# Two blocks of an expert's inner columns at a time: 2-tile by 1024-column weight units and one set of PSUM banks

**Trace summary.** How to read it: one execution, slowest core, us unless ns; L and a number is a source line. 1 busy time by engine, 2 the same in 40 slices (tenths; PEclk the granted TensorE clock), 3 DMA queues, 4 the chain that set the end, 5 groups by cost and what they waited for, 6 DMA issues and landing times.

```text
span 1456.6 us, 19642 instructions
## 1 busy us (share of the span) xinstructions
PE 1413.7 (97%) x7326; PEld 1197.0 (82%) x7326; DVE 1128.6 (77%) x875; ACT 947.5 (65%) x768; POOL 61.5 (4%) x86
## 2 busy tenths in 40 slices
PE   7999999999998899999999999999999999999996
PEld 5987999988886777888888888888888888888875
DVE  5554555446556699998888888888889888888997
ACT  4465443434555576777777777777777777777774
POOL 0011000000001000000000000000000000001000
PEclk9999999999999899999999999999999999999999
DMA  9733555556443699999999999999999999999991
GB/s 359 292 116 116 191 185 174 191 187 230 154 137 114 240 359 355 373 385 383 377 383 378 386 372 375 388 368 384 386 360 390 383 371 384 377 380 377 395 394 70
DMA packets 197018, 445.00 MB, mean 306 GB/s; under 512 B 7120, under 2 KB 30672, under 8 KB 196704
## 3 DMA queue, kind: packets, MB, share of 16 engines
q1 hardware_dynamic: 192304, 425.75, 79.9%
q0 software_dynamic: 4656, 18.45, 3.4%
HBM read 438.41 MB, written 5.77 MB: 305 GB/s over the span
## 4 chain that ended last, share of the span: by engine, by line
PE 89%; DVE 7%; ACT 3%; issue 1%; DMA 0%; POOL 0%; DVEq 0%; SPq 0%; ACTq 0%
PE ps L594 28%; PE ps L596 28%; PE ps L595 28%; DVE w_lo L1653 2%; PE ps L936 2%; ACT w_hi L1204 1%; DVE ps L1417 1%; DVE x_tok L1442 1%; DVE x_tok L1428 0%; PE ps L891 0%; PE ps L873 0%; ACT w_hi L1034 0%; DMA raw<-w_in 0%; PE ps L681 0%; DVE w_lo L1298 0%
## 5 line engine op out<-in xcount | busy, mean ns | idle before, releaser
L1653 DVE TENSOR_TENSOR w_lo<-raw,w_hi 128x2048 fp32r<-128x2048 f32 x333 | 762.0, 2291 | 99.7 <-ACT w_hi L1204 98.7
L1204 ACT ACTIVATE w_hi<-raw 128x2048 fp32r<-128x2048 f32 x333 | 639.1, 1920 | 223.2 <-PE ps L596 223.2
L594 PE MATMUL ps<-w_hi,g_hi 128*128 128x512 f32 x896 | 354.3, 395 | 0.0
L596 PE MATMUL ps<-w_lo,g_hi 128*128 128x512 f32 x896 | 349.7, 390 | 0.0
L595 PE MATMUL ps<-w_hi,g_lo 128*128 128x512 f32 x896 | 349.3, 390 | 0.0
L1298 DVE TENSOR_TENSOR w_lo<-raw,w_hi 128x2048 fp32r<-128x2048 f32 x69 | 157.9, 2291 | 141.7 <-ACT w_hi L1034 141.7
L1034 ACT ACTIVATE w_hi<-raw 128x2048 fp32r<-128x2048 f32 x69 | 132.0, 1912 | 101.4 <-PE ps L596 95.7
L596 PEld LDWEIGHTS ps<-w_lo,g_hi 128*128 128x128 f32 x896 | 168.2, 188 | 35.8
L594 PEld LDWEIGHTS ps<-w_hi,g_hi 128*128 128x128 f32 x896 | 168.4, 188 | 35.1 <-issue 2.1
L595 PEld LDWEIGHTS ps<-w_hi,g_lo 128*128 128x128 f32 x896 | 168.5, 188 | 33.3
L594 PE MATMUL ps<-w_hi,mT_hi 128*128 128x512 f32 x448 | 176.7, 394 | 2.4 <-DVE w_lo L1653 2.4
(11 more groups left out here) (266 smaller groups left out, 1228.7 us busy)
## 6 DMA issues: line engine op xcount, KB each, us to landing
raw<-e_gate SPq DMA_DIRECT2D x112, 1024.0 KB, 6.7
raw<-e_up SPq DMA_DIRECT2D x112, 1024.0 KB, 6.9
raw<-e_down SPq DMA_DIRECT2D x112, 1024.0 KB, 6.6
raw<-w_in SPq DMA_DIRECT2D x13, 1024.0 KB, 15.4
raw<-w_qkv SPq DMA_DIRECT2D x12, 1024.0 KB, 5.0
raw<-w_gate SPq DMA_DIRECT2D x11, 1024.0 KB, 5.2
raw<-w_up SPq DMA_DIRECT2D x11, 1024.0 KB, 5.2
raw<-w_down SPq DMA_DIRECT2D x11, 1024.0 KB, 4.9
```

The lines of the kernel that those rows point to most:

```text
L594: pe.matmul(o, a_hi, b_hi, start=first, stop=False, skip_group_check=True)
L596: return pe.matmul(o, a_hi, b_lo, start=False, stop=last, skip_group_check=True)
L1204: act.activation(w_hi[:, u % SPLIT, :], raw[:, u % RAW, :], ACT.Copy).then_inc(hi_ready, 1)
L1653: dve.tensor_tensor(w_lo[:, u % SPLIT, :], raw[:, u % RAW, :], w_hi[:, u % SPLIT, :].bitcast(F32), ALU.subtract).then_inc(lo_ready, 1)
```

**Old kernel.**

- median of 3 runs: 1455.77 us (1455.65 to 1458.19)
- the profiled execution: 1458.62 us, span 1456.6 us
- TensorE busy: 1413.7 us, 97%
- VectorE busy: 1128.6 us, 77%
- ScalarE busy: 947.5 us, 65%
- DMA: 445.00 MB, mean 306 GB/s; 376 to 387 GB/s in 100 us stretches of the experts
- chain that ended last: PE 89%, DVE 7%, ACT 3%
- L1204 ACT `w_hi<-raw`, one: 1920 ns
- L1653 DVE `w_lo<-raw,w_hi`, one: 2291 ns

**Computes.**

```python
for e in range(N_EXPERTS):
    h = jax.nn.silu(xt @ w_gate[e]) * (xt @ w_up[e])     # 1024 -> 3584
    y = y + combine[:, e:e + 1] * (h @ w_down[e])        # 3584 -> 1024
```

**Change tried.** The 7 blocks are taken in groups of 2, 2, 2 and 1. In a pair a gate or up unit holds 2 tiles of rows x 1024 columns (of the single block, 4 tiles x 512 columns as before), so a pair has four gate units, then four up units. Gate goes to banks 0 and 1 and up to banks 2 and 3 in every group. Silu runs for both blocks behind the last gate unit, the product for both behind the last up unit, the turns inside the gate units of the next group, and the down units of a group follow the up units of the next one. The order of an item is G4 U4, G4 U4 D4, G4 U4 D4, G2 U2 D4, D2, against G2 U2, six times G2 U2 D2, D2. The side work hangs on every sixth unit. The count of units, matmuls and bytes stays.

```diff
+GROUPS = tuple((b, min(2, E_BLOCKS - b)) for b in range(0, E_BLOCKS, 2))
...
-    for b in range(E_BLOCKS + 1):
-        if b < E_BLOCKS:
-            units += [("gate", b, 0), ("gate", b, 1), ("up", b, 0), ("up", b, 1)]
-        if b >= 1:
-            units += [("down", b - 1, 0), ("down", b - 1, 1)]
-    return units
+    for g, (b, n) in enumerate(GROUPS):
+        units += [("gate", g, q) for q in range(2 * n)]
+        units += [("up", g, q) for q in range(2 * n)]
+        if g >= 1:
+            units += [("down", g - 1, q) for q in range(2 * GROUPS[g - 1][1])]
+    return units + [("down", len(GROUPS) - 1, q) for q in range(2 * GROUPS[-1][1])]
...
-                for j, (kind, b, half) in enumerate(units):
+                for j, (kind, g, q) in enumerate(units):
                     u = U_MOE + j
                     free(item * ITEM_UNITS + u)
+                    b, n = GROUPS[g]
                     if kind == "down":
-                        src = e_down[e, b * 512 + half * 256:b * 512 + (half + 1) * 256, :]
-                        n = D
+                        n = 2
+                        src = e_down[e, b * 512 + q * 256:b * 512 + (q + 1) * 256, :]
                     else:
                         w = e_gate if kind == "gate" else e_up
-                        src = w[e, half * 512:(half + 1) * 512, b * 512:(b + 1) * 512]
-                        n = 512
-                    sp.dma_start(raw_slot(u, n), src.rearrange("(k p) n -> p k n", p=P)).then_inc(
+                        k = 2 * P * 2 // n
+                        src = w[e, q * k:(q + 1) * k, b * 512:(b + n) * 512]
+                    sp.dma_start(raw_slot(u, n * 512), src.rearrange("(k p) n -> p k n", p=P)).then_inc(
...
-                def first_product(j, b, g):
-
-                    for k2 in range(2):
-                        u = j + k2
-                        unit_ready(u)
-                        hi, lo = hi_slot(U_MOE + u, 512), lo_slot(U_MOE + u, 512)
-                        if b == 0 and g == 0:
-                            pe.wait_ge(g_lo_ready, item * 2 + (k2 + 1))
-                        for kk in range(4):
-                            k = 4 * k2 + kk
-                            m = mm3(bank(2 * (b % 2) + g), (g_hi[:, k, :], g_lo[:, k, :]),
-                                    (hi[:, kk, :], lo[:, kk, :]), k == 0, k == KC - 1)
-                        m.then_inc(unit_used, 1)
+                def first_product(j, b0, n, q):
+
+                    unit_ready(j)
+                    hi, lo = hi_slot(U_MOE + j, n * 512), lo_slot(U_MOE + j, n * 512)
+                    for kk in range(4 // n):
+                        k = q * (4 // n) + kk
+                        for h in range(n):
+                            c = slice(h * 512, (h + 1) * 512)
+                            m = mm3(bank(b0 + h), (g_hi[:, k, :], g_lo[:, k, :]), (hi[:, kk, c], lo[:, kk, c]),
+                                    k == 0, k == KC - 1)
+                    m.then_inc(unit_used, 1)
...
-                j = 0
-                for b in range(E_BLOCKS):
-                    if b < 2:
-
-                        if not first:
-                            pe.wait_ge(m_prod, blocks)
-                    else:
-                        pe.wait_ge(m_prod, blocks + (b - 1))
-                    first_product(j, b, 0)
-                    if b >= 1:
-                        turn(b - 1)
...
-                    first_product(j + 2, b, 1)
-                    j += 4
...
+                for j, (kind, g, q) in enumerate(units):
+                    b, n = GROUPS[g]
+                    if j % 6 == 0:
+                        between(j // 6)
+                    if kind == "gate":
+                        if q == 0 and not (first and g == 0):
+                            pe.wait_ge(m_silu, blocks + b)
+                        if g == 0 and q % 2 == 0:
+                            pe.wait_ge(g_lo_ready, item * 2 + (q // 2 + 1))
+                        first_product(j, 0, n, q)
+                        if g >= 1 and (q + 1) % n == 0:
+                            turn(b - 2 + (q + 1) // n - 1)
+                    elif kind == "up":
+                        if q == 0 and not (first and g == 0):
+                            pe.wait_ge(m_prod, blocks + b)
+                        first_product(j, 2, n, q)
+                    else:
+                        if q % 2 == 0:
+                            pe.wait_ge(mT_lo_ready, blocks + (b + q // 2 + 1))
+                        if g == 0 and q == 0 and not placed:
                             output_copied()
-                        second_product(j, b - 1, 0)
-                        if b == E_BLOCKS - 1:
-                            turn(b)
-                        second_product(j + 1, b - 1, 1)
-                        j += 2
-                pe.wait_ge(mT_lo_ready, blocks + E_BLOCKS)
-                second_product(j, E_BLOCKS - 1, 0)
-                if by_row:
-                    turn_tokens(item)
-                second_product(j + 1, E_BLOCKS - 1, 1)
+                        if j == ITEM_UNITS - 1 and by_row:
+                            turn_tokens(item)
+                        second_product(j, b + q // 2, q % 2)
+                        if g == len(GROUPS) - 2 and q == 1:
+                            turn(E_BLOCKS - 1)
...
-                    item_round(item, j + 1 + SPLIT)
-                    act.wait_ge(unit_used, base + (j + 2))
-                    if b == 0 and not first:
-                        act.wait_ge(m_prod, blocks - 1)
-                    elif b >= 2:
-                        act.wait_ge(m_prod, blocks + (b - 1))
-                    act.activation(m_g[:, b % 2, :], bank(2 * (b % 2)), ACT.Silu).then_inc(m_silu, 1)
-                    if b >= 1:
-                        hidden_hi(item, b - 1)
...
+                    if kind == "gate" and q == 2 * n - 1:
+
+                        act.wait_ge(unit_used, base + (j + 1))
+                        if not (first and g == 0):
+                            act.wait_ge(m_prod, blocks + b)
+                        for h in range(n):
+                            act.activation(m_g[:, h, :], bank(h), ACT.Silu).then_inc(m_silu, 1)
+                    if kind == "gate" and g >= 1 and (q + 1) % n == 0:
+                        hidden_hi(item, b - 2 + (q + 1) // n - 1)
+                    if kind == "down" and g == len(GROUPS) - 2 and q == 1:
+                        hidden_hi(item, E_BLOCKS - 1)
...
+                for j, (kind, g, q) in enumerate(units):
+                    b, n = GROUPS[g]
+                    if kind == "up" and q == 2 * n - 1:
+
+                        dve.wait_ge(unit_used, base + (j + 1))
+                        for h in range(n):
+                            dve.wait_ge(m_silu, blocks + (b + h + 1))
+                            dve.tensor_tensor(m_h[:, h, :], m_g[:, h, :], bank(2 + h), ALU.mult).then_inc(m_prod, 1)
+                    if j + SPLIT < ITEM_UNITS:
+                        item_rest(item, j + SPLIT)
+                    if j == 0 and placed:
                         output_lo(item - 1)
-                    item_rest(item, j + 1 + SPLIT)
...
-                    item_rest(item, j + 2 + SPLIT)
-                    dve.wait_ge(m_silu, blocks + (b + 1))
-                    dve.wait_ge(unit_used, base + (j + 4))
-                    dve.tensor_tensor(m_h[:, b % 2, :], m_g[:, b % 2, :], bank(2 * (b % 2) + 1),
-                                      ALU.mult).then_inc(m_prod, 1)
-                    item_rest(item, j + 3 + SPLIT)
...
+                    if kind == "gate" and g >= 1 and (q + 1) % n == 0:
+                        hidden_lo(item, b - 2 + (q + 1) // n - 1)
+                    if kind == "down" and g == len(GROUPS) - 2 and q == 1:
+                        hidden_lo(item, E_BLOCKS - 1)
...
+                    if j % 6 == 0 and j > 0:
+                        between(item, j // 6, first, by_row, placed)
```

More of the change, by code:

```diff
@@ L956, in output_copied, with between @@
                         pe.wait_ge(y_copied, item * 2)
-                j = 0
-                for b in range(E_BLOCKS):
-                    if b < 2:
-                        if not first:
-                            pe.wait_ge(m_prod, blocks)
-                    else:
-                        pe.wait_ge(m_prod, blocks + (b - 1))
-                    first_product(j, b, 0)
-                    if b >= 1:
-                        turn(b - 1)
-                    if 1 <= b <= 4 and placed:
-                        if b == 1:
+                def between(s):
+                    if 1 <= s <= 4 and placed:
+                        if s == 1:
                             output_copied()
-                        pe.wait_ge(y_added, item * 4 + (b - 4 * N_EXP))
-                        scatter(item, b - 1, bank(7))
-                    if b == 3 and by_row:
+                        pe.wait_ge(y_added, item * 4 + (s - 4 * N_EXP))
```

(96 more changed lines are left out.)

**After the run.** The kernel now needs 1.3% more time.

The changed kernel takes 1476.02 us (median of 4 runs, 1474.28 to 1478.05) against 1456.02 us (median of 4, 1455.65 to 1458.19) for the kernel before. The ratio is 1.0134, 95% interval 1.0121 to 1.0147: about 20 us slower. The profiled execution has a span of 1476.3 us (1456.6 before). TensorE is busy 1418.8 us (1413.7 before), and the number of matmuls is the same, 7326. 445.00 MB are moved as before, in 147866 packets instead of 197018, and over the whole span the loads of gate, up and down weights land in a median of 7.3, 7.0 and 7.4 us (6.7, 6.9 and 6.6 before).

The account below looks back on a forecast made before the run. TensorE was taken to bound the experts, 336 units at 2.72 us, about 914 us, unchanged; 0 to 0.5 us in a few places, in sum about 0.5 us, was allowed for VectorE's pairs. Forecast 1456.3 us, range 1454.3 to 1460.0.

Parts of the forecast that it names:

- The way to slower that was named: In the experts, each of 24 pairs meets other side work: TensorE waits 12 us in all, 1468 us; chance of slower 0.20.
- one set of banks costs no wait: Gate and up banks: Silu reads gate during four up units (10.9 us), up is read during the next four gate units.
- a block still has one turn through it: Bank 6 in the experts: each block keeps one turn through it; no wait or size was given for it.
- TensorE sets the time: In the experts TensorE is always busy; a unit starts every 2.72 us, so 336 units take about 914 us.
- no matmul was removed: In the experts the change removes no matmul; a unit is still 12 products of 512 columns.
- The wider rows: Weight loads in the experts: same bytes in longer rows, which may help transfers but are not what ends last; no size.
- Two products in a row: VectorE in the experts: some 1.2 us of slack takes up a pair, costing about 0.5 us in sum.
- the residues of the weights: Needed 5.44 us after a slot comes free; rounding and subtraction take 4.2 us, leaving some 1.2 us of slack.
- The delay: VectorE's chain of subtractions: one product delays it by about 0.4 us, made good in two units; two by about 1.0.

**Why the prediction was wrong.**

The prediction was 1456.3 us, range 1454.3 to 1460.0, with 0.20 for slower. The kernel took 1476.02 us, outside the range. The way to slower that was named, VectorE's paired products making TensorE wait 0.5 us at each of 24 pairs, did not happen.

**The main cause.** In each of the eight items the transposes of the sixth block's hidden values (its turn) wait for PSUM bank 6, which the turn of the fifth block filled one unit (2.72 us) earlier and which ScalarE and VectorE had not yet read out. The eight waits sum to 15.9 us. With the sixth block's turn (and its copy and residue) moved one unit later and nothing else changed the kernel took 1454.59 us, with it written to bank 7 1454.58 us, and with the bank's readers put ahead of the weight work 1455.16 us. With 16 more turns set one unit behind another there were 24 waits (45.8 us) and the kernel took 1515.61 us.

**The step that failed.** The prediction said that one set of banks costs no wait. It checked banks 0 to 3, where gate and up are gathered, and was right there: no wait for Silu or for a product of gate and up follows from them. Of bank 6 it said only that a block still has one turn through it. That counts the turns and not the distance between them. Before, the two closest turns of an item started 8.6 us apart (947.71 and 956.35), three units. In the changed order the turns of a pair are two units apart, but those of the last pair only one, since they hang on the gate units of the single block, which has half as many. TensorE and VectorE in the kernel before (start, length in us):

```profile
680.57 0.68 DVE L1302 TENSOR_TENSOR mT_lo<-ps,mT_hi 128x512 fp32r<-128x512 f32 x1
...
947.71 0.60 PE L936 MATMUL ps<-cst,m_h 128*128 128x128 f32 x4
...
956.35 0.60 PE L936 MATMUL ps<-cst,m_h 128*128 128x128 f32 x4
```

The sum was to be had from the profile before. ScalarE rounds a unit (1.92 us) and then copies the bank (0.59), VectorE subtracts a unit (2.29) and then takes the residue (0.68). Rounding, subtraction and residue alone make 1.92 + 2.29 + 0.68 = 4.9 us from the end of the unit that the turn follows. Against it stand 0.48 us for the turn (956.35 - 947.71 - 3 x 2.72) and 2.72 for the next unit, 3.2 us: 1.7 us of waiting as an estimate, against 1.82 measured. Two units apart there are 5.9 us, and it fits.

**What else the 20 us hold.** From the first matmul of the experts to TensorE's last the changed kernel needs 981.1 us in its profile, the kernel with the turn one unit later 959.4: 21.7 us. Five of the items take 121.1 us instead of 119.0, start to start. That is about 2.1 us for a wait listed as 1.82 to 1.84. Most of the difference is that the last matmul before a wait is shown with its full 0.39 us, while elsewhere the next one starts 0.227 us behind. After the wait that ended at 707.96 the clock fell to 0.50 for a few microseconds, and that item took 122.7 us: 1.6 us more. Behind the longest wait, 2.83 us in the last item, twelve matmuls took 5.27 us (1437.64 to 1442.91) where at 0.227 us each they take 2.72, 2.5 us more. The listed waits (15.9), 0.2 for each of the eight, and the clock's 1.6 and 2.5 make about 21.6 us. The prediction had no term for the clock. With the waits removed, in any of the three ways, no stretch of the experts was below full clock.

On this the Trainium skill, "TensorE: Matmul & The Clock Gate", section "What's actually happening", says that the gate knows a full and a half rate, and that how busy TensorE has lately been decides between them. The rows agree on the two rates: 1.00 between the stretches and 0.50 inside them. The length of one wait does not settle which it will be: the clock stayed at 1.00 behind a wait of 2.05 us in the first item and fell behind one of 1.90 us in the second.

The wait can't simply be dropped. The Trainium skill, "PSUM — Partial Sum Buffer", section "PSUM bank collisions raise a hardware error", says that the hardware neither arbitrates nor stalls when TensorE writes a bank that another engine reads, so the program has to keep them apart. No run here shows it. Another bank, a later turn or earlier readers are the ways out, and each of them was measured.

**What was right.** TensorE sets the time, no matmul was removed, and in the middle items nothing but bank 6 holds it up. There the changed kernel with the turn one unit later needs 119.04 to 119.05 us per item, the kernel before 118.96 to 118.98. The wider rows gained nothing there: a third fewer, larger packets, and loads that landed later (7.4 to 7.6 us against 6.5 to 6.9), neither of which ends last. Two products in a row were absorbed: 1.19 us, made good after two subtractions. TensorE never waited for the residues of the weights between 600 us and the end of the experts, and over the whole span it waited 2.4 us for those of the expert weights, before and after. The delay was put too high, though: about 0.4 us for one product and 1.0 for two. Subtractions start 2.72 us apart. Before, the one behind a product started at 684.36 where the next (687.00) puts it at 684.28, 0.1 us late. In the changed kernel the one behind two products started at 878.92 where the one ahead (875.52) puts it at 878.24, 0.7 us late.

**The size of what is left.** Without the stall the change is worth 1.7 us by the medians (1454.59 against 1456.31, ratio 0.9986, interval 0.9977 to 0.9996). Three small waits in the last item of the kernel before may be part of it: 0.45 us for `w_lo`, 0.34 for `m_h` and 1.83 for `y_lo`, against the last one alone, at 1.44 us. The profiled spans differ by more (4.3 us), but some of that lies ahead of the experts, where the granted clock from 460 to 480 us was 0.76 in one and 0.85 in the other. In the experts the two profiles differ by 1.4 us (960.8 and 959.4), and the last item, 127.3 us before and 125.8 with the change, has 1.5 of it less, while the six items ahead of it take 0.5 us more together. Which of the last item's waits or rows of work makes it was not isolated.

**What to carry to other kernels.**

When an order of work is regrouped, list every buffer with a single copy and the least distance between two uses of it, and set against it everything that its readers have in front of them in their queues; equal counts say nothing. The irregular last group is where the distance shrinks. A stall of an engine that is the bottleneck has to be priced with what its clock does afterwards, and its cure may be as small as the order of two instructions on another engine.

**What the runs showed of the hardware.**

A short stop can cost the clock, or not. In the changed kernel six waits of TensorE of 1.82 to 2.05 us left the granted clock at 1.00. Behind one of 1.90 us, ended at 707.96, the clock fell to 0.50 about 1.2 us after TensorE had started again, and in one of 2.83 us it fell before the wait was over. In the changed kernel with 16 more turns set one unit behind another five of 24 waits had such a stretch, with idle times of 1.88 to 2.84 us, and others of 1.88 to 2.04 us had none. One stretch, again in 2 us each:

```profile
646.00:648.00 2.00, 0.93 (x6) 0.86 (x7) 1.71 (x3) 1.38 (x2) 0.00 (x0) 0.88 0.99 350
648.00:650.00 2.00, 2.00 (x6) 1.61 (x5) 2.00 (x2) 0.40 (x1) 0.00 (x0) 0.50 0.91 326
650.00:652.00 2.00, 2.00 (x8) 1.56 (x8) 0.11 (x1) 0.00 (x0) 0.00 (x0) 0.77 0.98 399
```

The lost shares of the clock, 0.12, 0.50 and 0.23 of 2 us each, make 1.7 us. None of the 15 waits of 1.82 or 1.84 us that this kernel's trace lists between 775 and 1345 us had one behind it.

ScalarE and VectorE worked their queues in order here, and a wait of TensorE can be made of it. In the changed kernel a turn started at 825.47 and took 0.60 us, but ScalarE's copy of it started only at 827.49, behind a rounding of 1.92 us. With the copy of the bank (0.58 us) and its residue (0.68 us) moved ahead of one rounding and one subtraction, seven waits of about 1.9 us vanished and the last shrank. The Trainium skill, "TensorE: Matmul & The Clock Gate", section "Architectural detail: the array is 16× 32×32, not 1× 128×128", calls both queues strict FIFO; the run agrees.
